# One decoder layer on eight cores: weights in transfers of two chunks, and the token norm on ScalarE and TensorE

### What does this kernel compute?

```python
h = rms_norm(x, norm_g)                       # per token over 4096 channels
proj = h @ w_in                               # 4096 x 19504
pool_u, pool_z, q, nsa_z, kc, vc, ks, vs, kw, vw, nsa_g, merge_g = split(proj)
pool_out = pool_mixer(pool_u, pool_w, pool_scale) * silu(pool_z)   # windows 2, 4, 8, 16
o = nsa_sequence(q, ..., gates)               # compressed, selected and window attention
nsa_out = o * silu(nsa_z)
gm = sigmoid(merge_g + merge_bias)
y = gm[0] * (pool_out @ w_pool_up) + gm[1] * (nsa_out @ w_nsa_up)
return x + y @ w_out
```

### Which lines change?

Two consecutive chunks travel in one transfer: their columns lie side by side in HBM, so a row has 8 KB (2048 columns) or 10 KB (2560; in block 0 2656). The ring places pairs. Its room changes with time, since it lies beside and over arrays that are idle in a stage: 15360 columns (60 KB) up to the end of block 9, as long as the second half of `gate` is not written; then 13312 (52 KB); and, six pairs after the last chunk that reads `act`, 10240 more (together 92 KB) in the part of `act` that `y` does not use later. To make the room, `tok` has one buffer in place of two, so that `leave` waits for the turn of the block before, and small arrays are placed over idle ones.

The norm: ScalarE squares each piece of x (`square_x`, chunks 7, 10, ... 28), TensorE sums over the partitions with a 128x128 matrix of ones in fp32, two matmuls of 512 columns a piece (`sum_squares`, chunks 8, 11, ... 29), all into one PSUM bank, so every partition holds the sums of all tokens. VectorE picks each partition's own by a product with the identity and a sum along the row (`mean_squares`, chunk 31). GpSimd keeps the power.

The diff, cut to its core:

```diff
+PAIRED = [CHUNKS[c].width + CHUNKS[c + 1].width for c in range(0, N, 2)]
...
-RAW_COLS, HI_COLS = 10240, 6144
-RAW_AT, RAW_FREE = ring([k.width for k in CHUNKS], RAW_COLS)
+ACT_COLS, KEPT_COLS, GATE_COLS, BASE_COLS, HI_COLS = 2 * KT * T, 6144, KT * OWN, 13312, 6144
+RAW_COLS = ACT_COLS + 2 * GATE_COLS + BASE_COLS
+RING_FROM = ACT_COLS + GATE_COLS
+GATE_FREE_TO = END[MERGES[3]] // 2
+ACT_FREE_FROM = (END[B_LAST_IN] + 1) // 2
+
+def spans(m):
+    if m < GATE_FREE_TO:
+        return [(RING_FROM, RAW_COLS)]
+    if m < ACT_FREE_FROM + 6:
+        return [(RAW_COLS - BASE_COLS, RAW_COLS)]
+    return [(RAW_COLS - BASE_COLS, RAW_COLS), (KEPT_COLS, ACT_COLS)]
+
+PAIR_AT, PAIR_FREE = ring_of(PAIRED, spans)
...
-            for c in range(N):
-                if RAW_FREE[c]:
-                    sp.wait_ge(weights_free, RAW_FREE[c])
-                sp.dma_start(raw[:, raw_place(c)], source(c)).then_inc(landed(c)[0], 16)
-                if c % 2 == 0 and c // 2 + 1 < X_PIECES:
-                    load_x(c // 2 + 1)
+            for m in range(N // 2):
+                if PAIR_FREE[m]:
+                    sp.wait_ge(weights_free, 2 * PAIR_FREE[m])
+                sp.dma_start(pair_of(m), source(m)).then_inc(landed(2 * m)[0], 16)
+                if m + 1 < X_PIECES:
+                    load_x(m + 1)
...
-            for i in range(X_PIECES):
-                pool.wait_ge(x_landed[i], 16)
-                piece = x[:, i * XK:(i + 1) * XK, :].rearrange("p k t -> p (k t)")
-                if i == 0:
-                    g.tensor_tensor(x_sum[:], piece, piece, ALU.mult).then_inc(sum_done, 1)
-                else:
-                    pool.wait_ge(sum_done, i)
-                    g.tensor_tensor(x_sq[:], piece, piece, ALU.mult).then_inc(sq_done, 1)
-                    pool.wait_ge(sq_done, i)
-                    g.tensor_tensor(x_sum[:], x_sum[:], x_sq[:], ALU.add).then_inc(sum_done, 1)
...
+            def square_x(i):
+                if i >= 2:
+                    se.wait_ge(ss_psum, i - 1)
+                a.activation(x_sq[:, i % 2, :], x[:, i * XK:(i + 1) * XK, :].rearrange("p k t -> p (k t)"),
+                             ACT.Square).then_inc(sq_done, 1)
...
             def leave(b):
                 se.wait_ge(weights_free, END[b] + 1)
-                if b >= 2:
-                    se.wait_ge(block_turned, b - 1)
+                if b:
+                    se.wait_ge(block_turned, b)
...
+            def mean_squares():
+                dve.wait_ge(ss_psum, X_PIECES)
+                dve.wait_ge(tab_landed, 16)
+                token = tmp[:].rearrange("p (t h n) -> p t h n", t=TT, h=2)
+                for h in range(2):
+                    sums = ps[:, SIDE, h * T:(h + 1) * T]
+                    m = v.tensor_tensor(token[:, :, h, :], sums.rearrange("p (t n) -> p t n", t=TT),
+                                        ident.unsqueeze(1).to_broadcast([P, TT, P]), ALU.mult)
...
+            def sum_squares(i):
+                pe.wait_ge(sq_done, i + 1)
+                for n in range(XK // 2):
+                    m = mm(ps[:, SIDE, :], ones[:], x_sq[:, i % 2, n * BANK:(n + 1) * BANK], start=(i == 0 and n == 0),
+                           stop=(i == X_PIECES - 1 and n == XK // 2 - 1))
+                m.then_inc(ss_psum, 1)
```

More of the change, by code:

```diff
@@ L153, with ring_of @@
 CMP_AT = next(c for c, k in enumerate(CHUNKS) if k.kind == "compress")
-OFFSET = np.cumsum([0] + [P * k.width for k in CHUNKS if k.kind != "out"]).tolist()
+PAIRED = [CHUNKS[c].width + CHUNKS[c + 1].width for c in range(0, N, 2)]
+OUT_AT = START[B_OUT] // 2
+assert N % 2 == 0 and START[B_OUT] % 2 == 0
+OFFSET = np.cumsum([0] + [P * w for w in PAIRED[:OUT_AT]]).tolist()
 SPLITS = np.cumsum([k.kind != "compress" for k in CHUNKS]).tolist()
 def ring(widths, size):
-    places, free, at = [], [], 0
+    return ring_of(widths, lambda c: [(0, size)])
+def ring_of(widths, spans):
+    places, free, at, turn = [], [], 0, 0
     for c, w in enumerate(widths):
-        if at + w > size:
-            at = 0
+        while True:
+            lo, hi = spans(c)[turn % len(spans(c))]
+            at = max(at, lo) if at <= hi else lo
+            if at + w <= hi:
+                break
+            turn += 1
+            at = spans(c)[turn % len(spans(c))][0]
         under = [b for b in range(c) if places[b] < at + w and at < places[b] + widths[b]]
@@ L343, in up, with within, raw_of, lo_of @@
         return v.bitcast(F32)
-    def raw_place(c):
-        return slice(RAW_AT[c], RAW_AT[c] + CHUNKS[c].width)
+    def within(main, late, first, width):
+        if first < ACT_COLS:
+            return late[:, first - KEPT_COLS:first - KEPT_COLS + width]
+        return main[:, first - RING_FROM:first - RING_FROM + width]
+    def raw_of(c, n=None):
+        if n is None:
+            return within(raw, raw_late, RAW_AT[c], CHUNKS[c].width)
+        return within(raw, raw_late, RAW_AT[c] + n * BANK, BANK)
+    def lo_of(c, n=None):
+        if n is None:
+            return within(w_lo, lo_late, RAW_AT[c], CHUNKS[c].width)
+        return within(w_lo, lo_late, RAW_AT[c] + n * BANK, BANK)
     def hi_place(c):
@@ L358, in landed, with pair_of, source @@
     def landed(c):
[L359 to L365, removed]
+        return raw_landed[c // 2 % LANDED], 16 * (c // 2 // LANDED + 1)
+    def pair_of(m):
+        return within(raw, raw_late, PAIR_AT[m], PAIRED[m])
+    def source(m):
+        if m < OUT_AT:
+            return weights[OFFSET[m]:OFFSET[m + 1]].rearrange("(p w) -> p w", p=P)
+        return w_out[m - OUT_AT]
     def tile_range(b, first):
@@ L583, in _ @@
                     split_hi(c)
+                for i in range(X_PIECES):
+                    if c == SQ_AT + SQ_EVERY * i:
+                        square_x(i)
                 for b in range(BLOCKS):
@@ L1048, in turn @@
                     else:
-                        m = mm(turned[:, i, :], tok[:, b % 2, i * P:(i + 1) * P], fold[:, 0:OWN], start=True, stop=True)
+                        m = mm(turned[:, i, :], tok[:, i * P:(i + 1) * P], fold[:, 0:OWN], start=True, stop=True)
                 m.then_inc(block_turned, 1)
@@ L1257, in chunk @@
         return np.concatenate(columns, axis=1)
-    weights = np.concatenate([chunk(k).ravel() for k in CHUNKS if k.kind != "out"])
+    weights = np.concatenate([np.concatenate([chunk(CHUNKS[2 * m]), chunk(CHUNKS[2 * m + 1])], axis=1).ravel()
+                              for m in range(OUT_AT)])
     half_cols = D // HALVES
-    w_outs = [blocks(w_out[:, h * half_cols:(h + 1) * half_cols]) for h in range(HALVES)]
+    w_outs = [np.ascontiguousarray(blocks(w_out[:, h * half_cols:(h + 1) * half_cols])
+                                   .reshape(KT, 2, P, WIDTH).transpose(0, 2, 1, 3)).reshape(KT, P, 2 * WIDTH)
+              for h in range(HALVES)]
     small = np.concatenate([
```

137 lines of the change are left out of this document (70 added, 67 removed).

### Where does the old version spend its time?

The page is one execution under the profiler, slowest core; times in us unless marked ns, Lnnn a source line. Parts: engine busy times, 40 slices in busy tenths (PEclk is TensorE's granted clock), DMA queues, the critical chain, the costliest instruction groups (busy, mean ns, idle before and its releaser), DMA issues.

```text
span 1350.7 us, 13554 instructions; the slowest of 8 cores (1344.9 to 1350.7 us)
## 1 busy us (share of the span) xinstructions
PE 1205.2 (89%) x4986; PEld 913.6 (68%) x4986; DVE 1060.8 (79%) x922; ACT 903.9 (67%) x905; POOL 51.4 (4%) x29
## 2 busy tenths in 40 slices
PE   3689999999999999999999999998895878878887
PEld 3577777767788778788888777665563655544554
DVE  6967787778577888888887877787787777888887
ACT  4555767667466767767676766667777567776765
POOL 6400000000000000000000000000000000000000
PEclk8799998999988988888888888899899899999999
DMA  8689999999999999999999999999999799999997
GB/s 277 230 282 289 345 328 338 336 335 339 332 319 334 335 330 342 333 331 338 335 336 336 329 320 332 334 316 327 333 316 333 259 334 341 327 326 333 341 330 261
DMA packets 105858, 435.41 MB, mean 322 GB/s; under 512 B 11760, under 2 KB 12224, under 8 KB 105792
## 3 DMA queue, kind: packets, MB, share of 16 engines
q1 hardware_dynamic: 105792, 434.55, 96.6%
HBM read 433.97 MB, written 0.52 MB: 322 GB/s over the span
## 4 chain that ended last, share of the span: by engine, by line
PE 49%; DMA 31%; DVE 11%; ACT 6%; issue 2%; SPq 0%; ACTq 0%; DVEq 0%
DMA raw<-weights 26%; PE ps L1013 24%; PE ps L1027 15%; DVE w_lo L662 8%; ACT w_hi L461 5%; DMA raw<-w_out 5%; PE ps L1000 5%; DVE act L668 2%; PE ps L1049 2%; PE ps L964 1%; PE ps L1170 1%; PE ps L1185 1%; PE ps L1046 0%; DVE tmp L737 0%; DVE tmp L735 0%
## 5 line engine op out<-in xcount | busy, mean ns | idle before, releaser
L662 DVE TENSOR_TENSOR w_lo<-raw,w_hi 128x1024 fp32r<-128x1024 f32 (+1 forms) x711 | 959.3, 1375 | 255.1 <-ACT w_hi L461 250.5
L461 ACT ACTIVATE w_hi<-raw 128x1024 fp32r<-128x1024 f32 (+1 forms) x711 | 823.5, 1174 | 383.6 <-DMA raw<-weights 269.2
L1013 PE MATMUL ps<-w_hi,act 128*128 128x512 f32 x896 | 317.3, 438 | 67.7 <-DVE w_lo L662 66.4
L1013 PE MATMUL ps<-w_lo,act 128*128 128x512 f32 x896 | 299.7, 418 | 0.0
L1013 PEld LDWEIGHTS ps<-w_hi,act 128*128 128x128 f32 x896 | 171.8, 206 | 137.1 <-DVE w_lo L662 96.0
L1027 PE MATMUL ps<-w_hi,act 128*128 128x512 f32 x768 | 260.6, 423 | 0.0
L1013 PEld LDWEIGHTS ps<-w_lo,act 128*128 128x128 f32 x896 | 184.8, 206 | 40.1
L1027 PEld LDWEIGHTS ps<-w_hi,act 128*128 128x128 f32 x768 | 160.6, 211 | 31.2
L1027 PE MATMUL ps<-w_lo,act 128*128 128x512 f32 x384 | 161.2, 420 | 0.0
L1027 PEld LDWEIGHTS ps<-w_lo,act 128*128 128x128 f32 x384 | 81.3, 212 | 16.2
L1000 PE MATMUL ps<-w_hi,act 128*80 128x512 f32 x256 | 76.9, 425 | 6.7 <-DVE w_lo L662 6.3
(11 more groups left out here) (161 smaller groups left out, 615.6 us busy)
## 6 DMA issues: line engine op xcount, KB each, us to landing
raw<-weights SPq DMA_DIRECT2D x448, 512.0 KB, 10.0
raw<-weights SPq DMA_DIRECT2D x176, 768.0 KB, 8.7
raw<-w_out SPq DMA_DIRECT2D x64, 512.0 KB, 11.7
raw<-weights SPq DMA_DIRECT2D x16, 792.0 KB, 8.8
raw<-weights SPq DMA_DIRECT2D x16, 536.0 KB, 7.6
x<-x_t SPq DMA_DIRECT2D x8, 512.0 KB, 9.3
res<-x_res SPq DMA_DIRECT2D x1, 512.0 KB, 13.2
tab<-table SPq DMA_DIRECT2D x1, 336.5 KB, 7.9
```

The costliest lines, as they stand in the source:

```text
L461: a.activation(w_hi[:, hi_place(c)], raw[:, raw_place(c)], ACT.Copy).then_inc(hi_done, 1)
L662: v.tensor_tensor(w_lo[:, raw_place(c)], raw[:, raw_place(c)], up(w_hi[:, hi_place(c)]), ALU.subtract).then_inc(split_done, 1)
L1013: m = mm(ps[:, bank + n, :], st, w[:, n * BANK:(n + 1) * BANK], start=(k.first and part == 0), stop=(k.last and part == 1))
```

### What were the times without the change?

| | before |
|---|---|
| median of three runs | 1357.43 us |
| the profiled execution | 1352.5 us |
| its span, slowest core (of 1344.9 to 1350.7) | 1350.7 us |
| busy: PE, DVE, ACT, POOL | 1205.2, 1060.8, 903.9, 51.4 us |
| DMA | 435.41 MB, 322 GB/s over the span |

### What did the forecast say?

It took VectorE to slow the start, DMA and TensorE to be full from 400 to 850 us, then transfers to bound. Terms -17 - 13 - 4 + 2 + 1 = -31 gave 1326 us on the median's scale, range 1303 to 1350.

### Faster or slower?

The edit saved 2.4% of the run time.

The changed kernel takes **1323.89 us** (median of 9 runs, 1319.95 to 1345.52); the kernel before, run beside it, 1355.12 us (10 runs); the medians differ by 31.2 us. Two of the nine and one of the ten executions fell in a slower state, and the ratio, 0.9757 [0.9742, 0.9771], is taken over the others: 2.4% or 33 us faster. The forecast was 1326, 31 us less than the 1357.43 it started from. The profiled execution took 1324.5 us, 1322.7 of them span; its slowest core is core 5, where in the trace of before it was core 1.

The account below looks back on a forecast made before the run.

Parts of the forecast that it names:

- Start, -17: First 150 us: moving the norm off GpSimd frees VectorE's 24 us and transfers speed up; -17 us, ends -8 and -23.
- rival D: Start: TensorE takes VectorE's place through the fp32 sums; start gives 8, rows nothing, ring 2; 1347 us, chance 0.10.
- Rows, -13: Weight transfers from 150 us on: rows of 8 or 10 KB move faster; priced in full 20, taken -13, ends 0 and -20.
- B: Weight transfers: the rate shared between cores is the bound and row length changes nothing; 1339 us, chance 0.24.
- C: Start and rows come in full, -23 and -20, with -6 and nothing back; 1308 us, chance 0.12.
- TensorE in the middle: 400 to 850 us: TensorE is full, so rows gain at most its 3.8 us of idle time, say 3.
- what the prediction named as its danger: Middle of the kernel: the forecast is wrong if TensorE's clock falls further there, since TensorE is full already.
- The ring, -4 at the pooled wait: Pooling stage: more ring room lets transfers run on while TensorE waits for the pooled array; -4 us, 0 to -6.
- +2 at the beside-blocks: Pairs 195 to 211 have only three or four pairs ahead, leaving less slack; +2 us, 0 to +6.
- E: Two-chunk unit starves the DMA queue; 1390 us at 0.15 us gap per pair; sign: beside-stage DMA share below 0.95; chance 0.07.
- Costed at nothing: One `tok` buffer, and VectorE's seven norm instructions at chunk 31, where 1 to 2 us might show: both 0.
- Tail, +1: End of kernel: the last two chunks land together, so one more split of 1.06 us follows the last landing; +1 us.

Follow-up runs that it names:

- the one-pass sums: Changed kernel with squares and ones in fp32r, so each norm sum takes one TensorE pass, not two: 0.9725 of the kernel before.
- the two transfers: Changed kernel with each half of a pair as its own transfer with rows of 4 or 6 KB: 0.9907 of the kernel before.
- a product less: Changed kernel without the keys' and values' product of high weights and low part of x: 0.9669 of the kernel before, 9.5 us under the change.
- the third run on A: The whole changed kernel run again, on another chip, against the kernel before on that chip: 0.9732, -36.6 us.
- Without the late room: Changed kernel without the 10240 ring columns in `act`, ring ending with 52 KB: 0.9771 of the kernel before, 5.5 us over the change by medians.

### Why the prediction came out

The time fits, but not because each term did: the start gave 6 us less than priced and the rows 6 us more, and the two errors cancel. That the sum lands this close is luck.

- **Start, -17: missed in size, -11.** The mechanism was right: L713 at 0.42 us, no 24 us lost to GpSimd. The step that failed is the comparison of loads up to chunk 32, TensorE 80 to 83 us against DMA 79. It let both begin at 0. TensorE is busy 28.5 of the first 50 us, as its work comes with the chunks, and full from there on: 80 us of work and 21.5 of waiting at the start make some 100, and split 32 comes at 98.5 us on core 5, not at about 90. (The load itself was nearly right, 78.3 us busy up to the first matmul of chunk 32, but from a wrong reading: 62.7 is the work of the first 100 us, and before, core 1 comes to chunk 32 only at 111.9 us, with 74.6 of work.) The prediction left 6 us with TensorE; the rate lost 26.6 us before, of which 4 were latency and 11.3 came back, so it is nearer 11, and the one-pass sums show 6.8 of it directly. This is rival D in part, with passes of 592 ns where I had 700: D's price for the start, 8 us, is nearer than mine.
- **Rows, -13: missed in size, about -19.** By the stages: from split 40 to 136 -5.9, 136 to 264 -2.0, 424 to 520 -4.0, 552 to the end -7.5. These stages hold some of the ring's effect too; on A the whole change against the two transfers shows the rows by themselves, 20 us by the cores' medians and 24 by the ratios. The step that failed is the discount for a bound that the cores share. All eight cores move 341 to 343 GB/s between 1090 and 1280 us, the fit of two near points said 342.6, and it was right. B falls, and the rows' part of C holds. The rule I had weighed is that of the Trainium skill, HBM Reference, section Specifications (TRN2), with about 358 GB/s for each of two streaming cores. It is not contradicted by 341 to 343, and it was no reason for 333.
- **TensorE in the middle.** I had it leave the rows at most 3 us of the 450 from 400 to 850 us; in the traces of the result the whole stage from split 136 to 424 wins nothing (-2.0, then +2.5). From 400 to 850 us the clock did not fall further, 0.85 and 0.87 after 0.87 and 0.85. From 200 to 340 us it did: the cores were granted 0.83 to 0.84, before 0.86 to 0.96 (two of them in the earlier trace rows), and TensorE is busy 139 of the 140 us in place of 130 to 137. That is what the prediction named as its danger; the rate rose there all the same, from 336 or 337 to 340 to 343 GB/s. Core 5 of after:

```profile
200.00:340.00 140.00, 138.92 (x554) 113.96 (x553) 110.89 (x78) 95.82 (x84) 0.00 (x0) 0.83 1.00 340
```

- **The ring, -4 at the pooled wait and +2 at the beside-blocks: both near their price.** 520 to 552 is 5.6 us shorter, with nearly the wait of before, 11.1 us after 12.1; taking the room away costs 4.9 there. From 264 to 424 2.5 us are lost, hardly more than two runs of one kernel differ by, and the DMA share is 0.91 in two stretches, under the 0.95 that the prediction named as E's mark. It is not E's mechanism alone: TensorE is busy 49 of 50 us in both, and with a product less (above) the share rises and the stage is shorter. The waits of after at the pooled array, and the two stretches with the short lead (650 to 700, 750 to 800 us):

```profile
PE ps L1078 <- DVE pooled L801: 11.1, 2, 9.7
```

```profile
650.00:700.00 50.00, 49.78 (x208) 41.19 (x207) 41.75 (x39) 34.19 (x36) 1.91 (x1) 0.85 0.91 305
750.00:800.00 50.00, 49.05 (x199) 36.44 (x198) 37.47 (x34) 33.40 (x37) 0.00 (x0) 0.87 0.91 294
```

- **Costed at nothing.** One `tok` buffer: no copy waits for the turn. VectorE's seven instructions at chunk 31: it does wait for TensorE's last sum, 2.0 us, and three splits stand in a row behind; I had named 1 to 2 us for that. ScalarE's first copy to `tok` waits 2.2 us more for GpSimd's power.
- **Tail, +1: as priced.** ScalarE's wait for the last landing ends 9.4 us before the end (1313.34 to 1322.7), before 8.3; all cores have 9.4 to 9.5 after and 8.3 to 8.8 before. ScalarE's last copies after:

```profile
1313.34 1.07 ACT L497 ACTIVATE w_hi<-raw_late 128x1024 fp32r<-128x1024 f32 x1 [0.47 <-DMA raw_late<-w_out]
1314.31 1.14 ACT L494 ACTIVATE w_hi<-raw_late 128x512 fp32r<-128x512 f32 x2
```

### What carries over to other kernels?

When a load is moved from one engine to another, compare when each engine can start as well as how much it has to do: an engine that is fed by the transfers is idle early, and that time is not there for the new work. For a stream that keeps all DMA engines busy on all cores, the bytes of a row (4 or 8 KB here) set the rate, so lay two tiles side by side in HBM before making transfers larger or rings deeper. Where two engines are full in one stage, a gain on one is worth only what the other has left, and that differed between the chips here, as the granted clock did.

### What did the runs show of the hardware?

- **The cost of a row.** With all 16 engines busy, a 4 KB row takes an engine 16 x 4096 B / 332.75 GB/s = 197 ns, an 8 KB row 16 x 8192 B / 342 GB/s = 383 ns: some 11 ns per row and 186 per 4 KB, as the fit over 4 and 5 KB had it. On chip A all rates are 1% lower, 329 to 330 and 338.
- **A landing is that of the slowest engine.** Each transfer is spread over 16 engines. Between 1200 and 1340 us the mean time from the first engine's end to the last one's is 1.7 to 6.9 us by core in the change, 2.2 to 6.4 before, and up to 9.0 in the third run on A; the slowest core of the result, core 5, has 6.9, and cores 1, 2 and 7, which ended 7 to 12 us earlier, 1.7 to 2.2; but core 0, with 5.2, ended first of all. Without the late room it is 1.5 to 2.8 on all cores, and splits 552 to the end take 1.5 us less. What sets it no run here tells.
- **Cores of one run get different clocks at the start**: in four runs two neighbouring cores had 0.80 or 0.81 between 50 and 150 us and the other six 0.95 to 1.00, worth 7 to 9 us at split 40 where TensorE has no gap.
